# The scale of a modulation loaded by output columns and summed by VectorE, keys of two tiles side by side, shift first

**Profiler page.** How to read it: one execution, slowest core, us unless ns; L and a number is a source line. 1 busy time by engine, 2 the same in 40 slices (tenths; PEclk the granted TensorE clock), 3 DMA queues, 4 the chain that set the end, 5 groups by cost and what they waited for, 6 DMA issues and landing times.

```text
span 574.8 us, 10486 instructions; the slowest of 8 cores (567.5 to 574.8 us)
## 1 busy us (share of the span) xinstructions
PE 524.3 (91%) x3364; PEld 461.9 (80%) x3364; DVE 416.2 (72%) x604; ACT 327.2 (57%) x509; POOL 183.9 (32%) x143
## 2 busy tenths in 40 slices
PE   2699896999999999967889898999999999999995
PEld 0256584878787878756689898999999999999995
DVE  0556774979898989769798989667545568667865
ACT  2225673868685868492685825356666736434352
POOL 1015011546463636355790725495000000000000
PEclk9797997999999999999999999999999999999998
DMA  7997417333333332372224341553334667797501
GB/s 223 338 330 221 135 39 217 129 128 130 129 129 128 129 128 98 111 243 74 73 78 144 113 145 62 174 206 139 99 129 147 221 186 255 229 322 272 194 11 74
DMA packets 19830, 91.03 MB, mean 158 GB/s; under 512 B 3248, under 2 KB 3248, under 8 KB 12992
## 3 DMA queue, kind: packets, MB, share of 16 engines
q1 hardware_dynamic: 18912, 85.12, 43.9%
q0 software_dynamic: 576, 4.19, 2.1%
q10 hardware_dynamic: 288, 1.05, 0.6%
HBM read 89.30 MB, written 1.05 MB: 157 GB/s over the span
## 4 chain that ended last, share of the span: by engine, by line
PE 69%; DVE 10%; ACT 7%; issue 6%; DMA 4%; POOL 1%; DVEq 1%; ACTq 1%; POOLq 0%; SPq 0%
PE ps L709 11%; PE ps L711 11%; PE ps L710 11%; PE ps L636 4%; PE ps L637 4%; PE ps L638 4%; PE ps L687 4%; PE ps L689 3%; PE ps L688 3%; PE ps L586 2%; DMA xs<-xr 2%; PE ps L628 2%; DVE w_lo L1486 2%; DMA xt<-xt 2%; DVE m_lo L1650 1%
## 5 line engine op out<-in xcount | busy, mean ns | idle before, releaser
L1486 DVE TENSOR_TENSOR w_lo<-stage,w_hi 128x1024 fp32r<-128x1024 f32 x82 | 111.3, 1373 | 47.2 <-ACT w_hi L1045 47.2
L1045 ACT ACTIVATE w_hi<-stage 128x1024 fp32r<-128x1024 f32 x82 | 85.4, 1056 | 93.6 <-PE ps L711 90.9
L709 PE MATMUL ps<-h_own_hi,w_hi 128*128 128x256 f32 (+1 forms) x384 | 110.0, 286 | 4.0 <-DVE w_lo L1486 4.0
L710 PE MATMUL ps<-h_own_lo,w_hi 128*128 128x256 f32 (+1 forms) x384 | 108.6, 283 | 0.0
L711 PE MATMUL ps<-h_own_hi,w_lo 128*128 128x256 f32 (+1 forms) x384 | 108.4, 282 | 0.0
L2015 POOL TENSOR_TENSOR m_sum<-m_sum,m_part 128x512 f32<-128x512 f32 x56 | 74.2, 1338 | 99.0 <-ACT m_part L1057 98.9
L709 PEld LDWEIGHTS ps<-h_own_hi,w_hi 128*128 128x128 f32 x384 | 72.5, 189 | 5.1 <-issue 4.9
L711 PEld LDWEIGHTS ps<-h_own_hi,w_lo 128*128 128x128 f32 x384 | 72.6, 189 | 0.0
L710 PEld LDWEIGHTS ps<-h_own_lo,w_hi 128*128 128x128 f32 x384 | 72.2, 188 | 0.3 <-issue 0.2
L687 PE MATMUL ps<-kw_hi,xn_hi 128*128 128x512 f32 x112 | 46.1, 412 | 10.3 <-ACT m_part L1057 8.0
L1057 ACT ACTIVATE m_part<-ps,scale_bwd 128x512 f32<-128x512 f32 x56 | 38.1, 682 | 25.2 <-DVE m_sum L1501 21.8
(11 more groups left out here) (265 smaller groups left out, 1371.6 us busy)
## 6 DMA issues: line engine op xcount, KB each, us to landing
stage<-chunks SPq DMA_DIRECT2D x41, 1024.0 KB, 5.8
xs<-xr SPq DMA_DIRECT2D x17, 512.0 KB, 4.4
ada_w<-ada SPq DMA_DIRECT2D x8, 1024.0 KB, 14.6
xt<-xt SPq DMA_DIRECT2D x16, 512.0 KB, 5.7
xr_s<-xr SPq DMA_DIRECT2D x13, 512.0 KB, 3.4
gate_w<-ada POOLq DMA_DIRECT2D x4, 1024.0 KB, 6.4
gk_in<-gk SPq DMA_DIRECT2D x9, 256.0 KB, 5.8
wk_in<-wk SPq DMA_DIRECT2D x4, 512.0 KB, 24.0
```

Of the source, the lines that this page charges most:

```text
L709: pe.matmul(bank, lhs[0], rhs[0], start=first, stop=False)
L710: pe.matmul(bank, lhs[0], rhs[1], start=False, stop=False)
L1045: act.activation(w_hi[w_slot(n)][:, :, cols], stage[n % STAGES][:, :, cols], ACT.Copy).then_inc(chunk_hi, 1)
L1486: dve.tensor_tensor(w_lo[w_slot(n)][:, :, cols], stage[n % STAGES][:, :, cols], w_hi[w_slot(n)][:, :, cols].bitcast(F32), ALU.subtract).th ...
```

**Old kernel.**

- time, median of 3 runs: 576.04 us (574.54 to 582.5)
- profiled execution, span of the slowest core (core 3): 574.8 us
- spans of the 8 cores in it: 567.5 to 574.8 us
- TensorE busy: 524.3 us (91%)
- VectorE busy: 416.2 us (72%)
- ScalarE busy: 327.2 us (57%)
- mean granted TensorE clock, core 3: 0.973
- read from HBM, written: 89.30 MB, 1.05 MB

**Task.**

```
ada = jax.nn.silu(c) @ w_ada[l] + b_ada[l]            # c: 1 x 1024, w_ada: 1024 x 3072
shift, scale, gate = jnp.split(ada[:, None, :], 3, axis=-1)
h = rms_norm(x, g_pre[l]) * (1.0 + scale) + shift     # x: 2048 x 1024
proj = h @ w_in[l]                                    # 1024 x (pool, gates, q, k, v, lr_f, lr_b, ...)
...
la_f = log_sigmoid(lr_f @ gk_up_fwd[l] + gk_bias_fwd[l]) / 16
la_b = log_sigmoid(lr_b @ gk_up_bwd[l] + gk_bias_bwd[l]) / 16
...                                                   # gated linear attention, forward and backward
out = merged @ w_out[l]
x = x + gate * rms_norm(out, g_post[l])
```

**Patch.**

- Shift's four chunks of w_ada are loaded first. Scale's part of w_ada is stored transposed, with its output columns on partitions, in 8 blocks of 128 columns x 1024; each block follows with one row block of wk behind it (the last three row blocks of wk in one load).
- c is spread over the partitions by two products and goes through Silu there. One VectorE operation with an accumulated output (128x1024) and a small add then make one column of the scale; row block k of wk is scaled and split as soon as its column is there.
- The products of tile 0 and tile 1 with wk go block by block side by side, between the pieces of the shift's product; xt of both tiles, and the split of their rows for the states, are made ahead of the scale.
- wlr is loaded once (0.125 MiB) and copied three times by GpSimd, where it was loaded three times wide (0.5 MiB); it is scaled and split in two pieces.
- The gate's chunks, and the order of all rounds from round 2 on, are as before.

```diff
             def load_wk(i):
-                part = slice(2 * i, 2 * i + 2)
-                sp.dma_start(wk_in[:, part, :], wk_d[:, part, :]).then_inc(wk_loaded[i], 16)
-
+                sp.dma_start(wk_in[:, WK_LOADS[i], :], wk_d[:, WK_LOADS[i], :]).then_inc(wk_loaded[i], 16)
+
+            load_shift(0)
             load_stats(0)
-            load_ada(0)
-            load_ada(1)
+            load_shift(1)
             load_stats(1)
-            load_ada(2)
+            load_shift(2)
             load_xt(0)
-            for n in range(3, 2 * 4):
-                load_ada(n)
-            sp.dma_start(wlr_in[:, :, :], wlr_d).then_inc(wlr_loaded, 16)
-            load_wk(0)
+            load_shift(3)
             load_xt(1)
+            sp.dma_start(wlr_small[:, :, :], wlr_d).then_inc(wlr_loaded, 16)
             load_gk(0)
-            load_wk(1)
-            load_wk(2)
-            load_wk(3)
+            for k in range(5):
+                load_scale(k)
+                load_wk(k)
+            load_bias(0)
+            for k in range(5, KT):
+                load_scale(k)
             load_stats(2)
-            load_bias(0)
+            load_wk(5)
+            load_stats(3)
             load_xt(2)
-            load_xr(0)
+            load_xt(3)
             load_gk(1)
-            load_stats(3)
-            load_xt(3)
+            load_xr(2)
             load_stats(4)
-            load_xr(1)
             load_bias(1)
...
+            def spread_c():
+
+                pe.wait_ge(vecs_loaded, 32)
+                for j in range(2):
+                    pe.matmul(ps[:, K_BANK[j]], ones[0:1, :], c_row[0:1, 512 * j:512 * j + 512], start=True, stop=True).then_inc(c_spread, 1)
...
-            pe.wait_ge(consts_round, 3)
+            pe.wait_ge(consts_made, 1)
+            spread_c()
+            pe.wait_ge(consts_round, 1)
             shift_part_row(0)
+            shift_part_row(1)
             spread_rstd(0)
-            scale_column(0)
-            shift_part_row(1)
-            scale_column(1)
             shift_part_row(2)
-            scale_column(2)
+            spread_rstd(1)
             turn_shift(0)
             shift_part_row(3)
-            spread_rstd(1)
-            scale_column(3)
             turn_shift(1)
             low_rank_shift()
-            key_shift(range(2))
+            pe.wait_ge(consts_round, 3)
+            pe.wait_ge(h_ready, 1)
+
+            def both_keys(k):
+                keys_of(0, range(k, k + 1))
+                if k == 0:
+                    pe.wait_ge(h_ready, 2)
+                keys_of(1, range(k, k + 1))
+
+            for k in range(5):
+                key_shift(range(k, k + 1))
+                both_keys(k)
             low_rank(0)
-            keys_of(0, range(1))
+            both_keys(5)
+            key_shift(range(5, 6))
             gate_logits(0)
-            keys_of(0, range(1, 2))
+            both_keys(6)
             low_rank(1)
-            key_shift(range(2, 4))
-            keys_of(0, range(2, 5))
-            key_shift(range(4, KT))
-            spread_rstd(2)
-            keys(0, range(5, KT))
+            both_keys(7)
+            key_shift(range(6, KT))
             gate_logits(1)
             suffix(0)
-            keys(1)
+            spread_rstd(2)
+            shift_keys(0)
+            shift_keys(1)
+            spread_rstd(3)
             low_rank(2)
-            spread_rstd(3)
             pe.wait_ge(kd_ready, 1)
             keys_of(2, range(4))
             suffix(1)
...
-            def ada_sums(n):
-
-                slot = (2 * n + 1) % ADA
-                dve.wait_ge(ada_loaded[slot], 16 * ((2 * n + 1) // ADA + 1))
-                for k in range(KT):
-                    done = ada_summed if k == KT - 1 else ada_step
-                    a = ada_acc[:, n, k % 2, :]
-                    if k < 2:
-                        dve.tensor_scalar(a, ada_w[slot][:, k, :], c_act[:, k:k + 1], None, ALU.mult).then_inc(done, 1)
-                    else:
-                        dve.wait_ge(ada_step, (KT - 1) * n + k - 1)
-                        dve.scalar_tensor_tensor(a, ada_w[slot][:, k, :], c_act[:, k:k + 1], a, ALU.mult, ALU.add).then_inc(done, 1)
+            def scale_unit(k):
+
+                dve.wait_ge(scale_loaded[k], 16)
+                if k == 0:
+                    dve.wait_ge(consts_round, 3)
+                    dve.wait_ge(scale_ready, 1)
+                dve.scalar_tensor_tensor(scale_out[:, :], scale_w[k][:, :], vecs[:, V_GPRE + k:V_GPRE + k + 1], c_all[:, :],
+                                         ALU.mult, ALU.mult, accum_out=scale_sum[:, k:k + 1]).then_inc(scale_ready, 1)
+                dve.wait_ge(scale_ready, 2 * k + 2)
+                dve.tensor_tensor(h_scale[:, k:k + 1], scale_sum[:, k:k + 1], scale_base[:, k:k + 1], ALU.add).then_inc(scale_ready, 1)
...
+            split_rows(0)
             norm_xt(0)
             diagonal(1)
+            split_rows(1)
+            norm_xt(1)
             split_h(0)
-            ada_sums(2)
-            ada_sums(3)
...
+            scale_unit(0)
...
-            norm_xt(1)
             split_gk(0)
-            split_wk(range(2))
+            for k in range(1, 6):
+                scale_unit(k)
+                split_wk(range(k - 1, k))
+            multiply_wlr(0)
+            scale_unit(6)
+            split_wlr(0)
+            scale_unit(7)
+            multiply_wlr(1)
+            split_wlr(1)
             low_rank_lo(0)
-            split_h(1)
-            split_wk(range(2, 3))
+            split_wk(range(5, 6))
             add_bias(0)
-            split_wk(range(3, 6))
+            split_wk(range(6, KT))
             log_decay(0)
-            split_wk(range(6, KT))
             low_rank_lo(1)
             log_lo(0)
```

More of the change, by code:

```diff
@@ L106, in build_program @@
     wk_d = dram_in("wk", (P, KT, DK))
-    wlr_d = dram_in("wlr", (P, KT, P))
+    wlr_d = dram_in("wlr", (P, KT, 2 * RANK))
     gk_d = dram_in("gk", (SLOTS + 2, P, DK))
@@ L207, in build_program @@
     la = [a for a, _ in la_place]
-    soft = buf("soft", [P, DK], START, TAIL)
+    soft_place = place("soft", [P, DK], START, TAIL)
+    soft = soft_place[0]
     acc_place = [place(f"la_hi{s}", [P, DK], START, TAIL, F32R) for s in range(2)]
@@ L212, in build_program @@
     la_lo = [a for a, _ in la_lo_place]
-    kd_pair = buf("kd_pair", [P, DK], START, TAIL)
+    pair_place = place("kd_pair", [P, DK], START, TAIL)
+    kd_pair = pair_place[0]
     dec_place = [place(f"dec{s}", [P, DK], START, TAIL) for s in range(2)]
@@ L223, in build_program @@
     m_part = [buf(f"m_part{s}", [P, DK], START, TAIL) for s in range(2)]
-    ada_at = [xn_place[0][1], xn_place[2][1], xn_place[4][1]] + [at + 4 * KT * CHUNK * i for at in sums_at for i in range(2)]
-    ADA = len(ada_at)
-    ada_w = [nc.alloc_sbuf_tensor_at(f"ada_w{s}", [P, KT, CHUNK], F32, offset=at).ap() for s, at in enumerate(ada_at)]
+    shift_w_at = [at + 4 * KT * CHUNK * i for at in sums_at for i in range(2)]
+    shift_w = [nc.alloc_sbuf_tensor_at(f"shift_w{i}", [P, KT, CHUNK], F32, offset=at).ap() for i, at in enumerate(shift_w_at)]
+    scale_w = [nc.alloc_sbuf_tensor_at(f"scale_w{k}", [P, D], F32, offset=shift_w_at[k // 2] + 4 * D * (k % 2)).ap() for k in range(KT)]
     wk_in = nc.alloc_sbuf_tensor_at("wk_in", [P, KT, DK], F32, offset=kw_place[0][1]).ap()
@@ L314, in w_slot, with wk_load_of @@
         return n if n < 3 else (n + 1) % 2
+    WK_LOADS = [slice(k, k + 1) for k in range(5)] + [slice(5, KT)]
+    def wk_load_of(k):
+        return min(k, 5)
     def sem(name):
@@ L320, in build_program @@
     vecs_loaded, shift_ready = sem("vecs_loaded"), sem("shift_ready")
-    ada_loaded = [sem(f"ada_loaded{s}") for s in range(ADA)]
-    wk_loaded, wlr_loaded = [sem(f"wk_loaded{i}") for i in range(KT // 2)], sem("wlr_loaded")
+    c_spread = sem("c_spread")
+    shift_loaded, scale_loaded = [sem(f"shift_loaded{i}") for i in range(4)], [sem(f"scale_loaded{k}") for k in range(KT)]
+    wk_loaded, wlr_loaded, wlr_spread = [sem(f"wk_loaded{i}") for i in range(len(WK_LOADS))], sem("wlr_loaded"), sem("wlr_spread")
     wk_hi_ready, wk_ready, wlr_multiplied, wlr_hi_ready, wlr_ready = sem("wk_hi_ready"), sem("wk_ready"), sem("wlr_multiplied"), sem("wlr_hi_ready"), sem("wlr_ready")
     sums_ready = sem("sums_ready")
[L325 to L328, removed]
+    scale_ready, ada_rowed, row_copied, shift_turned = (sem(n) for n in (
+        "scale_ready", "ada_rowed", "row_copied", "shift_turned"))
+    lr_shift_ready, k_shift_done, k_shift_hi, k_shift_ready = (sem(n) for n in (
+        "lr_shift_ready", "k_shift_done", "k_shift_hi", "k_shift_ready"))
     xs_loaded, xr_loaded = sem("xs_loaded"), sem("xr_loaded")
@@ L359, in build_program @@
     own_consts = sem("own_consts")
[L360 to L363, removed]
+    pool_step, pooled_done, pooled_hi_ready, pooled_ready = (sem(n) for n in (
+        "pool_step", "pooled_done", "pooled_hi_ready", "pooled_ready"))
```

(63 more changed lines are left out.)

167 lines of the change are left out of this document (93 added, 74 removed).

**Estimate beforehand.** The prediction took the start to be bound by its loads and a chain behind them. Keys 14 us earlier, plus 2 us for tile 1's products, less 2 us for later waits, gave 14 us and 562 us, range 552 to 573.

**Effect.** New time over old: 1.0276, so slower.

The changed kernel takes 594.88 us in the median of six executions (591.02 to 595.65), the kernel before 577.39 us (574.54 to 582.5). The ratio is 1.0276, 95% interval 1.0231 to 1.032. Ratios here leave out executions in which one die is plainly longer than the other at a lower clock; of the changed kernel's six that leaves 591.02 and 592.23 us, and these too have single pairs of cores at a lower clock, which is the first thing to see.

What follows compares the result with a forecast made beforehand.

Steps and rivals of the forecast that it cites:

- close tile 0's keys 14 us earlier: Start of the kernel: tile 0's keys were to close at about 56 us instead of 70.2, a gain of 14 us.
- The landing of the last block of scale: Loads at the start: 12.5 MB ahead of and with that block at 332 GB/s, so it lands at about 40 us.
- Shift, forecast by about 28 us: Start of the kernel: shift done by about 28 us, with products with wk running while blocks land.
- VectorE keeps pace with the load of each block: During the scale loads: VectorE's 1.3 us per block, or 0.7 us for a split, fits within the 2.4 us load.
- The term of about 16 us of operations behind the last column: VectorE and ScalarE behind 40 us: remaining splits, low-rank rests, biases, decays, rms and norm, about 16 us with waits.
- The 2 us counted for tile 1's 24 products: Behind tile 0's keys: these products, formerly 5.5 us there, lie ahead, but VectorE's chain ends in their place; 2 us gained.
- The way to the other side that was named: TensorE at low clock up to 55 us, 3.4 us or more per block; 3 us left, 573 us; no separate chance given.
- from round 2 on nothing changes: Rounds after the start: no change forecast from round 2; later waits before that give back about 2 us.

**Why the prediction was wrong.**

It said 562 us, range 552 to 573, 62% for faster by over 2%; measured were 594.88 us and a ratio of 1.0276. The change was forecast to close tile 0's keys 14 us earlier, at about 56 us; it closes them 8.4 us later in the mean of the cores, at 77.9 us on core 3. The 22 us between 56 and 77.9 are 9 us of later loads, 4 us on VectorE behind them, and 9 us more in the stretch behind the last column of scale, of which 6 are queue order. And a low clock on some cores was not forecast at all.

**The main cause.** Two things make the measured outcome. First, the change puts three orders into the start that make it 8 us later on every core: wk's blocks are loaded among the scale's, the products of two tiles stand side by side in front of the logits that the decays need, and the shift's rest, which closes tile 0's keys, waits behind a norm of tile 2 that now waits for tile 1's logits. With those three put back and the rest of the change kept, the kernel took 573.97 us, ratio 0.9927 (0.9906 to 0.9948) to the kernel before; the changed kernel without any low clock had 1.0115 (1.0051 to 1.018). Second, in the measurement of the outcome each of six executions had two to six cores with a mean granted clock of 0.91 to 0.93, in the profiled one by 160 us with nothing granted above 0.81, and such a core always ended last; in that execution it is 10 of the 17 us that cores 2 to 5 lost. In a later measurement of the same program three of four executions had none of it, and the kernel before had it in two of twelve. Why the first measurement had it every time stays open, and so does whether the change makes it likelier.

**The landing of the last block of scale, 12.5 MB at 332 GB/s and so about 40 us, failed by 8 us.** It landed at 47.6 us in the mean of the cores, at 49.3 us on core 3: 262 GB/s from the start. The 332 GB/s were one window of the kernel before, from 40 to 50 us on one core. In the mean of the cores the first 20 us move only 256 GB/s (259 before the change), and from 20 to 40 us the changed kernel moves 298 GB/s where the kernel before moved 328, with the DMA engines at least 0.98 busy in both. With all blocks of scale loaded in a row, and wk behind them, these 20 us have 314 GB/s. The Trainium skill, DMA: Bandwidth & Descriptors, section Bandwidth, advises batches of 1 MiB or more and gives 341 GB/s for 1 MB, with one core loading and GpSimd issuing. The loads of this stretch go from 1 MiB to 0.25 and 0.5 MiB, and the lower rate fits that direction; 314 GB/s says that 0.5 MiB costs little of it, but no run here parts the small loads from their order. Shift, forecast by about 28 us, was a column at 33.4 us on core 3, and held VectorE for 0.9 us; the one load of scale that VectorE waited for was block 5, for 3.8 us.

**That VectorE keeps pace with the load of each block failed at the end.** It takes 2.2 us for a block and its split of wk, less than the 2.4 us that a block of scale and one of wk were given. But the last three blocks of scale come with no wk between them: on core 3 they land at 46.7, 48.0 and 49.3 us, and their columns are done at 48.3, 51.4 and 53.2, with the split of wk and the two pieces of wlr between them.

**The term of about 16 us of operations behind the last column was mis-sized, because it counted the wrong thing.** From the last column to the close of tile 0's keys core 3 took 25 us (53.0 to 77.9). Little of it is work: TensorE was busy 12 of the 20 us from 50 to 70. The sum added up operations and left out the order in which the queues hold them. The gate logits were ready at about 56.5 us and ran at 62.0, behind six products and a piece of shift; the shift's rest came at 77.0, behind a norm that waited on tile 1's logits. With the logits put ahead of those products and the shift's rest ahead of that norm, and nothing else changed, the stretch took 18.4 us in the mean of the cores instead of 24.5, and the keys closed at 71.2 us, where the changed kernel had 75.5 and 76.8. With all three orders put back it took 19.0 us, so the operations themselves were 3 us more than the term.

**The 2 us counted for tile 1's 24 products, done ahead of that point, were worth nothing.** With them put back behind tile 0's keys, the next steps came at the same time (92.4 against 92.5 us for the first states' product) and the ratio was 1.0119 against 1.0115. Before the change they filled the gap in which tile 2's h is made, and that gap stays: TensorE was busy 9.81 us of 70 to 80 us before and 6.03 after, on core 3.

**The way to the other side that was named, the low clock of 1.2 GHz up to 55 us with the products piling up behind the loads, did not happen so.** From 20 to 50 us the clock of core 3 was higher than before (0.84 against 0.74 in the mean). TensorE did run at 1.2 GHz in stretches between 52 and 87 us on all cores, but after its own waiting: on core 3 the clock fell at 56.0 us, after 8 us with 3.6 us of work, and at 66.2 us, after 3.4 us with 0.6 us of work. The 573 us given as its price were too little. A clock of 0.81 in dense work was not thought of.

**What held:** from round 2 on nothing changes, so what the start gains or loses reaches the end nearly whole, less about 1 us. The cores at full clock were 8 us later at the first states' product and 7 us later at the end, and the version that is 2.9 us earlier there is 3 to 4 us faster.

**What to carry to other kernels.**

Before moving work earlier, find the chain that the next stage really waits for (here scale, wlr, low-rank product, logits, decays) and ask of each moved operation whether it now stands ahead of that chain in the load queue or in an engine's queue; here the products with wk started 14 us earlier, and everything behind them came 8 us later. Put such orders back together before judging a change: one by one they brought the first product of the states 0.1 to 3.4 us earlier, all at once 11.7 us. Work that fills another operation's wait costs nothing where it is, and moving it forward leaves a hole: with tile 1's products moved back, no later step came later. And when the slowest core sets the time, read the clock of every core in every execution before explaining a difference by the code.

**What the runs showed of the hardware.**

- A granted clock of 0.81, between the 0.5 and 1.0 that all other stretches have, from 43 to 46 us on up to 204 to 206 us in cores 2 to 5 of one execution of the changed kernel. TensorE was busy all the time when it ended; cores of a pair (2 and 3, 4 and 5) fell together while 0, 1, 6 and 7, with the same program and the same load, stayed at 1.00 in their dense work. In other stretches of the same time these cores fell to 0.5 and rose only to 0.81. The Trainium skill, TensorE: Matmul & The Clock Gate, Part 1, describes a peak-current limiter that holds a die at 13/16 of the clock (0.8125) once three of its cores run dense products. The level agrees with 0.81. The reach does not: only one pair of each die was held here, and the kernel before ran dense products on all eight cores with no core's mean clock under 0.965 in 29 of the 31 executions made beside the experiments, so the measurement decides.
- It did not follow from one thing that was tried. Executions with some core at a mean clock of 0.93 or less: the changed kernel six of six, then one of four; with 40 added products under full loads none of four; with the logits ahead of the side-by-side products none of four, then two of ten; products apart two of four; scale ahead none of four; all three orders put back one of nine; the kernel before two of 31.
- In the changed kernel core 3 loaded at 200 GB/s in its first 10 us and at 320, 353 and 242 GB/s in the three windows of 10 us behind it, though the DMA engines were at least 0.98 busy in all three: a full DMA share is not one rate.
